# One decoder layer on 8 cores: cached-key products split with Pool, later gathers, wider group ends, weights by column block

## The diff under test

Five edits go together:

- The entry's weights lie in their tile by column block, so that each of the four loads writes 8 KB in a row in each partition, where it wrote pieces of 1 KB. ScalarE's square of a row tile moves to the end of the tile three before it.
- At the end of the state-space stage the first four value and key gathers wait until the 36 loads of the rows of y have landed.
- In attention the 96 slots of pairs of value and key steps go over the first 152 prompt steps, and the last 16 value steps two to a step over the last 8.
- VectorE multiplies three quarters of each of the 48 key tiles and Pool the fourth; the sum waits for both. Pool's gather goes 3 key steps ahead and no longer 4.
- The steps at a group's end stand further apart (squares 4 steps behind, mean and root 5, scale 7, turn 8, store 9), with two buffers for the combined output.

```diff
-def dve_key(g, T, bufs, qb, s_qb, v_qb):
+def dve_key(g, T, bufs, qb, s_qb, v_qb, quarter=False):
...
+    n = 3 if quarter else 4
...
-    g.dve.tensor_tensor(out=kt[:], in0=kt[:], in1=qb[:].unsqueeze(1).to_broadcast([128, 4, 512]), op=ALU.mult)...
+    g.dve.tensor_tensor(out=kt[:, 0:n], in0=kt[:, 0:n], in1=qb[:].unsqueeze(1).to_broadcast([128, n, 512]), op=ALU.mult)...
+    if quarter:
+        g.dve.wait_ge(g.k_quart, T - 15)
     g.dve.reduce_sum(out=g.sc[:, jj * 4:(jj + 1) * 4, :], in_=kt[:].rearrange("p t (a d) -> p t a d", d=64), axis=AX.X)...
+def pool_key(g, T, bufs, qb, s_qb, v_qb):
+    kt = bufs[T % len(bufs)]
+    if T % 16 == 0:
+        g.pool.wait_ge(s_qb, v_qb)
+    g.pool.tensor_tensor(out=kt[:, 3], in0=kt[:, 3], in1=qb[:], op=ALU.mult)._wait_ge(g.k_kt[T % 4], 16 * (T // 4 + 1)).then_inc(g.k_quart, 1)
...
-        winb = F("winb", [128, 8, DPROJ], BF16)
+        winb = F("winb", [128, 4, 8, 512], BF16)
...
-            pool.dma_start(out=winb[:, :, cb * 512:(cb + 1) * 512], in_=g.w_in[cb]).then_inc(s_w[cb], 16)
+            pool.dma_start(out=winb[:, cb], in_=g.w_in[cb]).then_inc(s_w[cb], 16)
...
+            act_square(2)
             for p, (c0, n) in enumerate(ORDER_IN):
...
-                if p + 2 < 17:
-                    act_square(p + 2)
...
                 act.activation(out=qkb[:n], in_=qkf[j][:n], func=AF.Copy)...
+                if p + 3 < 17:
+                    act_square(p + 3)
...
             pool.wait_ge(s_el, 8)
+            pool.wait_ge(s_yT, 36 * 16)
             pool.wait_ge(s_h, 16)
             for T in range(4):
                 pool_gather_v(g, T), pool_gather_k(g, 16 + T, g.kt)
...
-        t1, t2, of = F("at1", [128, 4, 128]), F("at2", [128, 4, 128]), F("aof", [128, 4, 128])
+        t2, of_ = F("at2", [128, 4, 128]), [F("aof%d" % j, [128, 4, 128]) for j in range(2)]
...
-        slot_of = {k * len(STEPS) // len(ORDER): x for k, x in enumerate(ORDER)}
+        slot_of = {m: [] for m in range(len(STEPS))}
+        for k, x in enumerate(ORDER):
+            slot_of[k * 152 // 96 if k < 96 else 152 + (k - 96) // 2].append(x)
...
             if kind == "k":
-                if T + 4 < 64:
-                    pool_gather_k(g, T + 4, kt_)
+                pool_key(g, T, kt_, qbc[s_ % 2], s_qb[s_ % 2], 16 * ((s_ - 1) // 2 + 1))
+                if 17 <= T < 61:
+                    pool_gather_k(g, T + 3, kt_)
...
-                if m - 5 in last_m:
-                    pe_turn(last_m.index(m - 5), ob, 128)
+                if m - 8 in last_m:
+                    pe_turn(last_m.index(m - 8), ob, 128)
...
-                if m - 3 in last_m:
-                    act_squares(last_m.index(m - 3), of, 128)
-                if m - 6 in last_m:
-                    act_store(last_m.index(m - 6))
+                if m - 4 in last_m:
+                    act_squares(last_m.index(m - 4), of_[last_m.index(m - 4) % 2], 128)
+                if m - 9 in last_m:
+                    act_store(last_m.index(m - 9))
...
-                if m - 3 in last_m:
-                    dve_mean(last_m.index(m - 3), 128)
-                if m - 4 in last_m:
-                    dve_scale(last_m.index(m - 4), of, ob, 128)
+                if m - 5 in last_m:
+                    dve_mean(last_m.index(m - 5), 128)
+                if m - 7 in last_m:
+                    dve_scale(last_m.index(m - 7), of_[last_m.index(m - 7) % 2], ob, 128)
```

More of the change, by code:

```diff
@@ L83, in sample_setup @@
     g.v_in, g.v_done = [g.sem("v_in%d" % j) for j in range(4)], g.sem("v_done")
+    g.k_quart = g.sem("k_quarter")
     g.k_kt = [g.sem("k_kt%d" % j) for j in range(4)]
@@ L121, in pool_gather_v @@
                               in_offset=bass.IndirectOffsetOnAxis(ap=g.idx[:, T // 16, T % 16:T % 16 + 1], axis=0)).then_inc(g.v_in[T % 4], 16)
-def dve_key(g, T, bufs, qb, s_qb, v_qb):
+def dve_key(g, T, bufs, qb, s_qb, v_qb, quarter=False):
     kt, jj = bufs[T % len(bufs)], T % 16
+    n = 3 if quarter else 4
     if jj == 0:
         g.dve.wait_ge(s_qb, v_qb)
-    g.dve.tensor_tensor(out=kt[:], in0=kt[:], in1=qb[:].unsqueeze(1).to_broadcast([128, 4, 512]), op=ALU.mult)._wait_ge(g.k_kt[T % 4], 16 * (T // 4 + 1)).then_inc(g.k_prod, 1)
+    g.dve.tensor_tensor(out=kt[:, 0:n], in0=kt[:, 0:n], in1=qb[:].unsqueeze(1).to_broadcast([128, n, 512]), op=ALU.mult)._wait_ge(g.k_kt[T % 4], 16 * (T // 4 + 1)).then_inc(g.k_prod, 1)
+    if quarter:
+        g.dve.wait_ge(g.k_quart, T - 15)
     g.dve.reduce_sum(out=g.sc[:, jj * 4:(jj + 1) * 4, :], in_=kt[:].rearrange("p t (a d) -> p t a d", d=64), axis=AX.X)._wait_ge(g.k_prod, T + 1).then_inc(g.k_red, 1)
+def pool_key(g, T, bufs, qb, s_qb, v_qb):
[3 more added lines that the diff above has]
+    g.pool.tensor_tensor(out=kt[:, 3], in0=kt[:, 3], in1=qb[:], op=ALU.mult)._wait_ge(g.k_kt[T % 4], 16 * (T // 4 + 1)).then_inc(g.k_quart, 1)
 ORDER_IN = [(SEQ, NSC)] + [(128 * i, 128) for i in range(16)]
@@ L290, in pe_qkv @@
                 for kc in range(8):
-                    m = pe.matmul(pqk[p % 2][:n, cb, :], lhsT=hn(p)[:, kc, :], rhs=winb[:, kc, cb * 512:(cb + 1) * 512], start=(kc == 0), stop=(kc == 7))
+                    m = pe.matmul(pqk[p % 2][:n, cb, :], lhsT=hn(p)[:, kc, :], rhs=winb[:, cb, kc, :], start=(kc == 0), stop=(kc == 7))
             m.then_inc(s_pqk, 1)
@@ L298, in pe_qkv @@
             for kc in range(8):
-                m = pe.matmul(pvu[u % 2][:n, :], lhsT=hn(p)[:, kc, :], rhs=winb[:, kc, 1024:1536], start=(kc == 0), stop=(kc == 7))
+                m = pe.matmul(pvu[u % 2][:n, :], lhsT=hn(p)[:, kc, :], rhs=winb[:, 2, kc, :], start=(kc == 0), stop=(kc == 7))
             m.then_inc(s_pvu, 1)
@@ L306, in pe_u @@
                 for kc in range(8):
-                    m = pe.matmul(pvu[u % 2][:, :], lhsT=winb[:, kc, 1536 + cu * 128:1536 + (cu + 1) * 128], rhs=hnB[b % 2][:, kc, :], start=(kc == 0), stop=(kc == 7))
+                    m = pe.matmul(pvu[u % 2][:, :], lhsT=winb[:, 3, kc, cu * 128:(cu + 1) * 128], rhs=hnB[b % 2][:, kc, :], start=(kc == 0), stop=(kc == 7))
                 m.then_inc(s_pvu, 1)
@@ L314, in pe_u_samples @@
                 for kc in range(8):
-                    m = pe.matmul(pvu[USE["us"] % 2][:, NSC * cu:NSC * cu + NSC], lhsT=winb[:, kc, 1536 + cu * 128:1536 + (cu + 1) * 128], rhs=hnS[:, kc, :], start=(kc == 0), stop=(kc == 7))
+                    m = pe.matmul(pvu[USE["us"] % 2][:, NSC * cu:NSC * cu + NSC], lhsT=winb[:, 3, kc, cu * 128:(cu + 1) * 128], rhs=hnS[:, kc, :], start=(kc == 0), stop=(kc == 7))
             m.then_inc(s_pvu, 1)
@@ L1074, in sp_samples @@
                     sp.wait_ge(g.k_prod, 32)
+                    sp.wait_ge(g.k_quart, 16)
                 sp.dma_start(out=qbc[s_ % 2][:], in_=AP(g.qscr.tensor, s_ * 512, [[0, 128], [1, 512]])).then_inc(s_qb[s_ % 2], 16)
@@ L1081, in dve_sample @@
                     dve.wait_ge(s_pdz, s_)
-                dve_key(g, T, kt_, qbc[s_ % 2], s_qb[s_ % 2], 16 * ((s_ - 1) // 2 + 1))
+                dve_key(g, T, kt_, qbc[s_ % 2], s_qb[s_ % 2], 16 * ((s_ - 1) // 2 + 1), quarter=True)
             elif jj == 0:
@@ L1107, in pe_sample @@
             if jj == 0:
-                turned = sum(l + 5 < m for l in last_m)
+                turned = sum(l + 8 < m for l in last_m)
                 if turned:
@@ L1168, in pe_prompt @@
                     pe_qk(m + 1)
-                if m in slot_of:
-                    pe_sample(m, *slot_of[m])
+                for x in slot_of[m]:
+                    pe_sample(m, *x)
                 pe_av(m)
-                if m - 5 in last_m:
-                    pe_turn(last_m.index(m - 5), ob, 128)
+                if m - 8 in last_m:
+                    pe_turn(last_m.index(m - 8), ob, 128)
         def pe_end(k):
@@ L1202, in act_prompt @@
                 qlo = max(kb - 4 * (gi % 4), 0) * 128
-                if m in slot_of:
-                    act_sample(*slot_of[m])
+                for x in slot_of[m]:
+                    act_sample(*x)
                 for c in range(2):
@@ L1213, in act_prompt @@
                     act_out(gi, 0), act_out(gi, 1)
-                if m - 3 in last_m:
-                    act_squares(last_m.index(m - 3), of, 128)
-                if m - 6 in last_m:
-                    act_store(last_m.index(m - 6))
+                if m - 4 in last_m:
+                    act_squares(last_m.index(m - 4), of_[last_m.index(m - 4) % 2], 128)
+                if m - 9 in last_m:
+                    act_store(last_m.index(m - 9))
             act_out(15, 2)
-            act_squares(15, of, 128)
+            act_squares(15, of_[1], 128)
         def act_end(k):
@@ L1229, in act_squares @@
             act.wait_ge(s_of, x + 1)
+            if x:
+                act.wait_ge(s_ms, x)
             for qt in range(4):
@@ L1257, in dve_combine @@
             row = lambda c: rz[:, :, c].unsqueeze(2).to_broadcast([128, 4, 128])
+            t1 = of_[gi % 2]
             dve.wait_ge(s_osb, 3 * gi + 3)
+            if gi >= 2:
```

(23 more changed lines are left out.)

## The computation

```python
hn = rmsnorm(x, norm_mix); proj = hn @ w_in            # q | k | v | u
q, k = rope_partial(q, pos), rope_partial(k, pos)
o = attend(q, k, v, lam)                               # prompt: causal; sample: cache + itself
    # s = einsum('bqhcd,bkhcd->bchqk', q, k) / 8;  p = softmax(s)
    # o = einsum('bhqk,bkhe->bqhe', p[:, 0] - lam * p[:, 1], v)
o = rmsnorm(o, subln_g, SUBLN_EPS) * (1 - lambda_init)
z = ssm_mixer(u, ...)                                  # complex diagonal scan, GELU, GLU
x = x + concat([o, z]) @ w_o
x = x + conv_ffn(rmsnorm(x, norm_ffn), ...)
y = rmsnorm(x, final_norm)                             # outputs: y, k, v, SSM and conv states
```

## Baseline

| | before |
|---|---|
| median of 3 runs | 1401.41 us (1390.37 to 1409.48) |
| profiled execution: its time, its span | 1390.56 us, 1388.9 us |
| busy share: PE, DVE, ACT, Pool | 74%, 64%, 39%, 27% |
| spans of the 8 cores | 1366.0 to 1388.9 us |

### Its profile

One profiled execution on the slowest core, in us unless ns is written; L12 is line 12 of the kernel. 1 busy time (PEld: TensorE's weight loads), 2 busy tenths in 40 slices (PEclk: granted clock), 3 DMA queues, 4 the chain that ended last, 5 costly groups with the idle time before them and its releaser, 6 DMA issues.

```text
span 1388.9 us, 18303 instructions; the slowest of 8 cores (1366.0 to 1388.9 us)
## 1 busy us (share of the span) xinstructions
PE 1029.9 (74%) x6114; PEld 513.9 (37%) x6152; DVE 883.8 (64%) x1258; ACT 547.5 (39%) x1115; POOL 375.1 (27%) x344
## 2 busy tenths in 40 slices
PE   1568894434154775674866898899999999999998
PEld 0234442222022332332433344354444444444443
DVE  3696778798246998888985176566666565622223
ACT  2335665333123564654644542333333333311111
POOL 3213433277504663645643210000010000000000
PEclk9778997555577796787977999999999999999999
DMA  9744665001637899999997967122234321032331
GB/s 175 181 162 164 209 210 169 13 30 56 136 99 175 216 250 236 249 258 242 228 270 165 158 136 289 48 54 53 54 71 83 60 39 32 0 109 106 106 121 48
DMA packets 64978, 189.59 MB, mean 136 GB/s; under 512 B 10436, under 2 KB 25540, under 8 KB 56696
## 3 DMA queue, kind: packets, MB, share of 16 engines
q0 software_dynamic: 30656, 124.79, 39.0%
q1 hardware_dynamic: 34232, 63.63, 13.7%
HBM read 216.49 MB, written 29.62 MB: 177 GB/s over the span
## 4 chain that ended last, share of the span: by engine, by line
PE 42%; DVE 23%; issue 11%; DMA 11%; POOL 5%; ACT 5%; SPq 2%; ACTq 0%; DVEq 0%; POOLq 0%
PE opx L1572 12%; PE opx L1499 9%; PE opx L1494 6%; DVE s_kt L129 5%; DVE s_sc L130 4%; PE opx L1422 3%; PE fpa L1494 3%; DMA kt_early<-cache_k,s_idx 2%; POOL ass L1240 2%; DMA winb<-w_in 2%; PE pvu L307 2%; PE s_pso L1120 1%; DMA uS<-ys_scr 1%; ACT ajunk L1233 1%; DMA oxt<-xp 1%
## 5 line engine op out<-in xcount | busy, mean ns | idle before, releaser
L1499 PE MATMUL opx<-hn2T,wup 128*128 128x410 bf16 (+1 forms) x880 | 171.9, 337 | 14.3 <-DVE mT L1539 9.4
L1209 ACT ACTIVATE eE<-psS 128x512 bf16<-128x512 f32 (+3 forms) x320 | 153.4, 533 | 71.3 <-PE psS L1148 37.3
L1572 PE MATMUL opx<-wdb,mT 128*128 128x512 bf16 (+1 forms) x733 | 162.2, 381 | 3.6 <-DVE mT L1539 2.9
L1142 PE MATMUL psS<-qkT 64*128 64x512 bf16 (+3 forms) x320 | 66.1, 404 | 78.4 <-ACT eE L1209 66.5
L1494 PE MATMUL opx<-hn2T,wup 128*128 128x412 bf16 (+1 forms) x592 | 116.9, 340 | 0.0
L1499 PEld LDWEIGHTS opx<-hn2T,wup 128*128 128x128 bf16 x880 | 79.6, 97 | 99.7 <-issue 45.8
L130 DVE TENSOR_REDUCE s_sc<-s_kt 128x32 f32<-128x2048 f32 x48 | 109.7, 2286 | 1.7
L129 DVE TENSOR_TENSOR s_kt<-s_kt,s_qbc 128x2048 f32<-128x2048 f32 x48 | 109.6, 2284 | 1.6 <-DMA s_kt<-cache_k,s_idx 1.1
L1510 ACT ACTIVATE cbuf<-opx,f_cvb,f_cvw 128x410 f32<-128x410 f32 (+1 forms) x74 | 51.3, 694 | 146.6 <-PE opx L1494 146.6
L113 POOL DMA_INDIRECT s_kt<-cache_k,s_idx x48 | 86.3, 1798 | 80.6 <-DVE s_sc L130 66.2
L1572 PEld LDWEIGHTS opx<-wdb,mT 128*128 128x128 bf16 (+1 forms) x748 | 72.8, 98 | 92.9 <-issue 5.5
(11 more groups left out here) (278 smaller groups left out, 1736.8 us busy)
## 6 DMA issues: line engine op xcount, KB each, us to landing
wup<-w_up POOLq DMA_DIRECT2D x22, 512.0 KB, 6.9
xt<-xp SPq DMA_DIRECT2D x16, 512.0 KB, 6.5
oxt<-xp SPq DMA_DIRECT2D x16, 512.0 KB, 6.7
xscr<-oxt SPq DMA_DIRECT2D x16, 512.0 KB, 3.0
dxt<-xscr SPq DMA_DIRECT2D x16, 512.0 KB, 3.2
o_yp<-dxt SPq DMA_DIRECT2D x16, 512.0 KB, 2.6
wdb<-w_down POOLq DMA_DIRECT2D x22, 256.0 KB, 8.6
winb<-w_in POOLq DMA_DIRECT2D x4, 1024.0 KB, 20.6
```

The lines of the kernel that those rows point to most:

```text
L1142: a = pe.matmul(psS[(2 * m + c) % 3][:, qlo:512], lhsT=kT[64 * c:64 * c + 64, h, kb * 128:(kb + 1) * 128], rhs=qT[64 * c:64 * c + 64, h, Q ...
L1209: act.activation(out=eE[i % 4][:, qlo:512], in_=psS[i % 3][:, qlo:512], func=AF.Exp, scale=0.125)._wait_ge(s_qk, i + 1).then_inc(s_ex, 1)
L1499: m = pe.matmul(pg[x % 2][:, :nb], lhsT=wup[1][w % 2][:, kc, k * 128:(k + 1) * 128], rhs=hn2T[:, kc, 2 + c0:2 + c0 + nb], start=(kc == 0), ...
L1572: m = pe.matmul(px[i % 2][:n, hf, :], lhsT=mT[:, fc, c0:c0 + n], rhs=wdb[:, fc, hf * 512:(hf + 1) * 512], start=(fc == 0), stop=(fc == NFC ...
```

## On the chip

Slower: a run takes 2.1% more time than it did.

| | before | after |
|---|---|---|
| median | 1405.45 us (4 runs, lowest 1390.37) | 1425.67 us (4 runs, lowest 1425.21) |
| ratio, 95% interval | | 1.0212 [1.0116, 1.0308] |
| profiled execution: its time, its span | 1390.56, 1388.9 us | 1426.06, 1424.5 us |
| first key product of attention starts | 434.2 us | 425.1 us |
| last key sum ends | 746.2 us | 784.5 us |

The kernel is slower, by 2.1% (1.2 to 3.1). Runs with one die at a lower clock are left out of the ratio, so it is not the quotient of the medians. The spans of the two profiled executions differ by 35.6 us, and the table places them: attention starts 9.1 us earlier, its key stretch is 47.4 us longer, and what follows is alike.

The account below looks back on a forecast made before the run. It took attention, with VectorE working nearly 90% of the time in its middle, to hold most of the gain. Group ends 25, quarter 5, y rows 12 and first weights 8 made 50 us off 1401: 1351 us, range 1320 to 1388.

Parts of the forecast that it names:

- The quarter: In attention, Pool's share of the key multiply takes 27 us off VectorE's products, of which 5 us was counted as saved.
- The forecast's own sentence on the other side: In attention, Pool, held out and queued behind value gathers, paces pairs at about 7 us; near 1415 us, chance 0.07.
- That Pool gets nothing done beside a product: In attention, Pool is held out while VectorE's product runs, 1.71 us within about 4.9 us a pair.
- The gathers as the next limit: In attention, DMA share near 1 and keys three steps ahead: a faster pace soon meets the gathers; no separate size.
- Group ends, 25 us: In attention, spreading the group ends returns most of VectorE's 33 us of waits; 25 us counted.
- The y rows, 12 us: Outside attention, y rows loaded alone take about 5 us, not 17.23 behind the gathers, returning 12 us.
- The first weights, 8 us: Outside attention, the first weight load, 26.44 us on the chain, saves 8 us in longer pieces.
- Doubled values, neutral: At attention's end, value steps taken two a step were expected to be about neutral.

## Review

### Why the prediction was wrong

It forecast 1351 us (1320 to 1388), and the change took 1425.67 us, 2.1% slower than before. The main cause is the order of Pool's instructions: its multiply of each key tile's fourth quarter stands behind a value gather that waits for TensorE, and VectorE's sum of the tile waits for the multiply, 65.5 us in all. With the multiply moved ahead of that gather and nothing else altered, the kernel took 1378.93 us, 0.987 of before [0.984, 0.990]; without the quarter it took 1376.64 us, 0.986 [0.983, 0.989]. The stretch from the first key product to the last key sum was 312.0 us before, 359.4 us in the change, 310.5 us with the multiply ahead and 305.0 us without the quarter.

**The quarter, forecast to save 5 us: this is the step that failed.** It lengthened the stretch by 54.4 us (359.4 against 305.0). The forecast added up Pool's work for a pair of gathers, 4.9 us, and set it against VectorE's 4.0 us. It added durations and left out the wait in front of the value gather: Pool stood 142.1 us for TensorE's value steps. The durations were about right: from 605.61 to 615.64 us, where Pool waited under 1 us in front of a value gather, two pairs took 5.0 us each. The wait costs only when VectorE needs what stands behind it. In a kernel that leaves the multiply out Pool stood 148.0 us for the same value steps, and the stretch was 302.5 us. VectorE's time shows the loss: against whole products it waited 65.5 us more for the multiply, 11.0 us less for Pool's root and 3.7 us less for gathers, and was busy 5.7 us longer: 56.5 us in sum, against the 54.4 measured. A key step took 7.5 us (359.4 over 48).

The waits suggest a ring, which no run tried by itself: the sum waits for Pool, Pool for TensorE's value step, TensorE for ScalarE's exponentials (80.7 us, 63.8 before), and ScalarE at group ends for VectorE (40.3 us in front of the squares, 32.1 before, and 41.8 us through TensorE in front of the store, 35.3 before), whose combine and scale stand behind the late sum. TensorE's granted clock over the stretch was 0.80 in the change and 0.81 before, so it does not explain the loss; with whole products it was 0.85.

The forecast's own sentence on the other side described this queue, at about 7 us a step and 1415 us; the mechanism was seen and its chance, 7%, was misjudged. It started from 6.3 us a pair; by the stretch of the kernel before it was 6.5 us (312.0 over 48).

**That Pool gets nothing done beside a product: right, but only half.** The forecast counted that Pool is held out and not that VectorE is. A product took 3.49 us behind a gather and multiply on Pool, where 1.75 us is the median. Over the stretch the change kept VectorE busy 280.7 us, and 250.7 us with Pool's multiply left out, so the quarter takes 24.3 us of products off VectorE (275.0 with whole products to 250.7) and gives it 30.0 us of stretched instructions. The Trainium skill, page "SBUF — State Buffer", section "SBUF: two separate sides", calls the port pair that VectorE and GpSimd (here Pool) share an exclusive lock, against which the loser blocks, and counts VectorE operations in a two-port mode, or with two inputs in SBUF against a GpSimd operation that reads SBUF, among those that take it. The trace agrees in which instructions stretched: the product (1755 to 1880 ns at the mean), the scale (348 to 572) and the small 128x4 product (244 to 910), while the one-input sum stood at 2286 ns in every run. Which of two wins can't be read from the recorded starts: the product recorded at 600.33 us ended 1.6 us after the multiply recorded at 600.91.

**The gathers as the next limit: right, and nearer than thought.** With the fourth quarter multiplied by nobody the stretch was 302.5 us, 2.5 us below whole products: the DMA share was 1.00, and VectorE's wait for key gathers rose from 3.7 to 35.9 us. So of the 24.3 us taken off VectorE this kernel keeps 2.5 us even when Pool neither holds VectorE up nor makes it wait. Its gathers go three key steps ahead and with whole products four; that difference was not tried by itself. With every second value gather left out and whole products the stretch was 297.7 us at a share of 0.70, where VectorE's own 274.0 us are the likely limit. Neither leaves much. That the gathers alone hold the stretch at 302.5 us was not isolated: a run without the fourth quarter's multiply and with half the value gathers was not made.

**Group ends, 25 us: too much.** Without the quarter, VectorE's waits for squares and root fell from 33.2 us before to 17.1 us, but the stretch only by 7.0 us (312.0 to 305.0). VectorE ran ten more instructions in it, since the key steps now reach over 152 prompt steps and so over more group ends, and it was busy 3.8 us longer. This edit was not run by itself.

**The y rows, 12 us: right in size, by two misses that nearly cancel.** From the first output matmul of the state-space stage to the first key product it was 167.6 us before (266.6 to 434.2) and 155.1 us in the change (270.0 to 425.1), 12.5 us less. In the five other kernels with this edit it was 155.8 to 159.3 us, and 171.3 us in the one other without it. The y rows took 3.26 us where they took 17.23, and the gate's matmuls started 16 us sooner, 19.5 us sooner counted from the stage's first output matmul. Then the later gathers kept Pool from the stage's end until 407.5 us, 6 us after VectorE was done; the forecast has no such term. The gathers did land before the first key step, as forecast: VectorE waited for none.

**The first weights, 8 us: nothing.** The samples' values were ready to multiply at 35.45 us instead of 43.54, 8.1 us sooner, but the first early key product started at 60.9 us and before at 60.2. The last of the small loads for the state-space columns landed 25.2 us after its issue, against 20.3 before, and VectorE waits for it in program order: it went on at 51.6 us, where it had gone on at 41.9. In the profiled pair the gain was passed to a wait for another load. The state-space stage's first output matmul came at 265.4 to 271.7 us in the six kernels with the new entry, and at 265.9 and 266.6 us in the two without it. The entry's two edits, weights and squares, were not run one by one.

**Doubled values, neutral: right.** The rest after the last key sum took 51.5 us against 53.0. With whole products it took 53.8 us, and with half the value gathers left out as well 36.8 us, so the gathers set it and not the dealing of steps.

### What to carry to other kernels

Before handing part of a step to an engine that also issues transfers, read what stands in front of it in that engine's program order: a wait that was harmless as long as the engine ran ahead becomes part of every step. Put such work ahead of the waits, and price it on both engines: here a two-operand product on VectorE ended 1.6 us after Pool's multiply, nearly its whole 1.75 us, instead of overlapping it. And ask what limits the stretch once the busiest engine is relieved: here 24 us less work on VectorE was worth 2.5 us.

### What the runs showed of the hardware

- VectorE and Pool stretch each other in both directions. Before, Pool's key gather of 0.94 us at the least took 2.25 us beside a product; after, VectorE's 1.75 us product took up to 3.60 us, and a 128x4 instruction 910 ns at the mean in place of 244.
- With the DMA share at 1.00 over 302.5 us of key and value gathers, the engines moved 240 GB/s by the profile's count (24 value gathers less took 12 MB off it, 0.5 MB each, the size of the bf16 tile that one fills); a key gather landed in 17.9 us at the median then, and in 8.2 us at a share of 0.80.
- The stage's end waited for Pool well after Pool's last gather was issued: that instruction ended at 391.7 us, and Pool's part of the end came at 407.5 us. The DMA engines stood at a share of 0.97 from 404 to 405 us and of 0.03 from 406 us on, so it came within 2 us of the transfers' end; whether it waits for them was not tried.
